# Two sample streams per core on four cores, in place of four streams on two

### What does this kernel compute?

```python
def gla_chunk(S, chunk):
    q, k, v, g = chunk
    b = jnp.cumsum(g, axis=1)
    b_last = b[:, -1]
    qg, kg, kd = q * jnp.exp(b), k * jnp.exp(-b), k * jnp.exp(b_last[:, None] - b)
    A = jnp.where(mask, jnp.einsum('bthd,bshd->bhts', qg, kg), 0.0)
    o = jnp.einsum('bhts,bshv->bthv', A, v) + jnp.einsum('bthd,bhdv->bthv', qg, S)
    S_new = jnp.exp(b_last)[..., None] * S + jnp.einsum('bshd,bshv->bhdv', kd, v)
    return S_new, o
# FFN: (silu(x @ w_gate) * (x @ w_up)) @ w_down
# outputs: y_prompt, y_sample, GLA state of the prompt, GLA states of the samples, SGU v rows of the samples
```

### What does the change do?

STREAMS goes from 4 to 2 and SAMPLE_CORES from 2 to 4. Each sample core now owns two streams, each in a block of 32 rows of which 16 are real and the rest zero; the masks leave the padding rows out of the states. State tensors, state products, key masks and updates are those of two streams. An update group of a head now fits one PSUM bank, so the wait of heads 2 and 3 on the first update goes. Cores 6 and 7 no longer repeat prompt roles. The SBUF place held back for the stage keeps its size. The host gathers the real rows of the padded outputs.

```diff
-STREAMS = 4
+STREAMS = 2
-SAMPLE_CORES = 2
+SAMPLE_CORES = 4
-        sb("rest_of_stage", [P, 2 * D + HEADS * STREAMS * DV])
+        sb("rest_of_stage", [P, HALF + 6 * BANK])
-        UPDATE_BANKS = ((banks[0], banks[1]), (banks[4], banks[5]), (banks[0], banks[2]), (banks[1], banks[3]))
+        UPDATE_BANKS = (banks[0], banks[4], banks[1], banks[3])
...
-                    bank = UPDATE_BANKS[h][j // 2]
                     dve.scalar_tensor_tensor(states[:, h, j, :], states[:, h, j, :], e_last[:, h, j + 1:j + 2],
-                                             bank[:, j % 2 * DV:(j % 2 + 1) * DV], ALU.mult, ALU.add).then_inc(upd_done, 1)
+                                             UPDATE_BANKS[h][:, j * DV:(j + 1) * DV], ALU.mult, ALU.add).then_inc(upd_done, 1)
...
                     pe.wait_ge(km_ready, SEGMENTS)
-                    if h >= 2:
-                        pe.wait_ge(upd_done, STREAMS)
                     for j in range(STREAMS):
-                        mm = pe.matmul(UPDATE_BANKS[h][j // 2][:, j % 2 * DV:(j % 2 + 1) * DV], k_masked[:, j, h * DH:(h + 1) * DH],
+                        mm = pe.matmul(UPDATE_BANKS[h][:, j * DV:(j + 1) * DV], k_masked[:, j, h * DH:(h + 1) * DH],
                                        v_rows[:, 1, h * DV:(h + 1) * DV], start=True, stop=True)
...
-def masks(sample):
+def masks(sample, length):
...
+    block = OWN // STREAMS
+    real = (row < OWN) | ((row - OWN) % block < (length if sample else block))
...
-    consts = np.stack([s == t, same & upto, same & after, after, fold, own_twice, upto], axis=1).astype(np.float32)
+    consts = np.stack([s == t, same & upto, same & after & real[:, None], after, fold, own_twice, upto], axis=1).astype(np.float32)
...
-        own = slice(OWN + j * block, OWN + (j + 1) * block)
+        own = slice(OWN + j * block, OWN + j * block + length)
...
-        x[2 * P - OWN:] = w["x_sample"][streams].reshape(OWN, d)
+            at = slice(j * block, j * block + length)
+            x[P + OWN + j * block:P + OWN + j * block + length] = w["x_sample"][streams][j]
```

More of the change, by code:

```diff
@@ L1410, in weight_stream @@
     return np.stack(chunks)
-def masks(sample):
+def masks(sample, length):
     s, t = np.arange(P)[:, None], np.arange(P)[None, :]
     row = np.arange(P)
-    segment = np.where(row < OWN, 0, 1 + (row - OWN) // (OWN // STREAMS) if sample else 1)
+    block = OWN // STREAMS
+    real = (row < OWN) | ((row - OWN) % block < (length if sample else block))
+    segment = np.where(row < OWN, 0, 1 + (row - OWN) // block if sample else 1)
     same = segment[:, None] == segment[None, :]
@@ L1421, in masks @@
     own_twice = (s >= OWN) & ((s == t) | (s == t + OWN))
-    consts = np.stack([s == t, same & upto, same & after, after, fold, own_twice, upto], axis=1).astype(np.float32)
+    consts = np.stack([s == t, same & upto, same & after & real[:, None], after, fold, own_twice, upto], axis=1).astype(np.float32)
     segments = np.zeros((P, 8), np.float32)
     segments[:OWN, 0] = 1
-    block = OWN // STREAMS
     for j in range(STREAMS):
-        own = slice(OWN + j * block, OWN + (j + 1) * block)
+        own = slice(OWN + j * block, OWN + j * block + length)
         segments[own if sample else slice(OWN, P), j + 1] = 1
@@ L1448, in core_inputs @@
         length = w["x_sample"].shape[1]
-        x[2 * P - OWN:] = w["x_sample"][streams].reshape(OWN, d)
+        block = OWN // STREAMS
         state = w["state_gla"][0, streams]
+        bias = np.zeros((groups, OWN), np.float32)
         for j in range(STREAMS):
-            at = slice(j * length, (j + 1) * length)
-            spatial[OWN + j * length:OWN + (j + 1) * length, :, at] = w_s[:, :length, :length].transpose(2, 0, 1)
-        bias = np.concatenate([b_s[:, :length]] * STREAMS, axis=1)
+            at = slice(j * block, j * block + length)
+            x[P + OWN + j * block:P + OWN + j * block + length] = w["x_sample"][streams][j]
+            spatial[OWN + j * block:OWN + j * block + length, :, at] = w_s[:, :length, :length].transpose(2, 0, 1)
+            bias[:, at] = b_s[:, :length]
     return {"x": x.reshape(2, P, d), "state": np.ascontiguousarray(state.transpose(2, 1, 0, 3)), "spatial": spatial,
@@ L1478 @@
         role = core % (PROMPT_CORES + SAMPLE_CORES)
-        cores.append(dict(common, **masks(role >= PROMPT_CORES), **core_inputs(w, role)))
+        cores.append(dict(common, **masks(role >= PROMPT_CORES, w["x_sample"].shape[1]), **core_inputs(w, role)))
     nc = bacc.Bacc("TRN2", target_bir_lowering=False, num_devices=1, dynamic_dma_scratch_size=8192)
@@ L1487, with sample_rows @@
     prompt, sample = range(PROMPT_CORES), range(PROMPT_CORES, PROMPT_CORES + SAMPLE_CORES)
+    length = w["x_sample"].shape[1]
+    def sample_rows(name):
+        return np.concatenate([got[c][name].reshape(STREAMS, OWN // STREAMS, -1)[:, :length] for c in sample])
     return (np.concatenate([got[c]["y_out"] for c in prompt]).reshape(w["x_prompt"].shape),
-            np.concatenate([got[c]["y_out"] for c in sample]).reshape(w["x_sample"].shape),
+            sample_rows("y_out").reshape(w["x_sample"].shape),
             got[PROMPT_CORES - 1]["state_out"][:, :, 0].transpose(1, 0, 2).reshape(1, 1, heads, dk, dv),
             np.concatenate([got[c]["state_out"].transpose(2, 1, 0, 3) for c in sample]).reshape(w["state_gla"].shape),
-            np.concatenate([got[c]["v_out"] for c in sample]).reshape((1,) + w["x_sample"].shape[:2] + (half_sgu,)))
+            sample_rows("v_out").reshape((1,) + w["x_sample"].shape[:2] + (half_sgu,)))
```

### What did one profiled run look like?

One profiled execution on the slowest core, in us unless ns is written; L12 is line 12 of the kernel. 1 busy time (PEld: TensorE's weight loads), 2 busy tenths in 40 slices (PEclk: granted clock), 3 DMA queues, 4 the chain that ended last, 5 costly groups with the idle time before them and its releaser, 6 DMA issues. The chain is left out here.

```text
span 985.0 us, 11621 instructions; the slowest of 8 cores (962.8 to 985.0 us)
## 1 busy us (share of the span) xinstructions
PE 927.9 (94%) x4738; PEld 763.0 (77%) x4738; DVE 703.5 (71%) x516; ACT 574.5 (58%) x475; POOL 70.4 (7%) x83
## 2 busy tenths in 40 slices
PE   5999999999999999899999999999799998998887
PEld 4999999999988777688777688776567875776666
DVE  6464454454465476987888888777788998988886
ACT  5443434334444571776666776666666656866674
POOL 2000000000000032110000000000004430000000
PEclk8999999999997998999999999999799889999999
DMA  9999655554554662999999999999999999999990
GB/s 287 288 331 338 212 193 174 196 185 139 204 174 138 212 208 69 296 266 320 336 339 345 334 337 342 340 334 337 339 334 340 257 313 319 346 341 334 329 368 24
DMA packets 39012, 268.90 MB, mean 273 GB/s; under 512 B 4976, under 2 KB 5248, under 8 KB 7536
## 3 DMA queue, kind: packets, MB, share of 16 engines
q1 hardware_dynamic: 36016, 257.33, 78.6%
q0 software_dynamic: 2944, 10.83, 4.1%
HBM read 265.00 MB, written 3.15 MB: 272 GB/s over the span
## 5 line engine op out<-in xcount | busy, mean ns | idle before, releaser
L549 DVE TENSOR_TENSOR wlo_sb<-raw_sb,whi_sb 128x2048 fp32r<-128x2048 f32 x245 | 567.6, 2329 | 220.6 <-ACT whi_sb L305 219.3
L305 ACT ACTIVATE whi_sb<-raw_sb 128x2048 fp32r<-128x2048 f32 x245 | 465.4, 1909 | 281.9 <-DMA raw_sb<-weights 134.7
L998 PE MATMUL bank<-whi_sb,xhi_sb 128*128 128x512 f32 (+1 forms) x376 | 152.1, 405 | 3.7 <-DVE xlo_sb L597 2.1
L999 PE MATMUL bank<-wlo_sb,xhi_sb 128*128 128x512 f32 (+1 forms) x376 | 148.8, 396 | 0.0
L1000 PE MATMUL bank<-whi_sb,xlo_sb 128*128 128x512 f32 (+1 forms) x376 | 148.6, 395 | 0.0
L1079 PE MATMUL bank<-xhi_sb,whi_sb 128*128 128x256 f32 x496 | 138.9, 280 | 0.0
L1081 PE MATMUL bank<-xhi_sb,wlo_sb 128*128 128x256 f32 x496 | 138.4, 279 | 0.0
L1080 PE MATMUL bank<-xlo_sb,whi_sb 128*128 128x256 f32 x496 | 138.4, 279 | 0.0
L998 PE MATMUL bank<-whi_sb,h_hi_sb 128*128 128x512 f32 x320 | 128.5, 402 | 4.5 <-DVE wlo_sb L549 4.1
L999 PE MATMUL bank<-wlo_sb,h_hi_sb 128*128 128x512 f32 x320 | 126.3, 395 | 0.0
L1000 PE MATMUL bank<-whi_sb,h_lo_sb 128*128 128x512 f32 x320 | 126.3, 395 | 0.0
(11 more groups left out here) (201 smaller groups left out, 756.2 us busy)
## 6 DMA issues: line engine op xcount, KB each, us to landing
raw_sb<-weights SPq DMA_DIRECT2D x244, 1024.0 KB, 27.2
z_sb<-norm_post POOLq DMA_DIRECT2D x4, 512.0 KB, 10.7
states_sb<-state POOLq DMA_DIRECT2D x1, 2048.0 KB, 24.3
state_out<-states_sb POOLq DMA_DIRECT2D x4, 512.0 KB, 15.2
ln_rows_sb<-sgu_ln_g POOLq DMA_DIRECT2D x6, 256.0 KB, 10.5
ln_rows_sb<-sgu_ln_b POOLq DMA_DIRECT2D x6, 256.0 KB, 14.9
x_sb<-x SPq DMA_DIRECT2D x2, 512.0 KB, 4.9
v_out<-v_sb POOLq DMA_DIRECT2D x1, 768.0 KB, 9.9
```

The costliest lines, as they stand in the source:

```text
L305: act.activation(whi[:, n % NHI, 0:width(n)], raw[n % NRAW][:, 0:width(n)], ACT.Copy).then_inc(w_hi, 1)
L549: dve.tensor_tensor(wlo[n % NRAW][:, 0:width(n)], raw[n % NRAW][:, 0:width(n)], whi[:, n % NHI, 0:width(n)].bitcast(F32), ALU.subtract).th ...
L998: pe.matmul(out, hi, w[0], start=start, stop=False)
L999: pe.matmul(out, hi, w[1], start=False, stop=False)
```

### How long did it take before?

| | us |
|---|---|
| median of 3 runs | 986.08 (983.3 to 987.53) |
| profiled execution, span of the slowest core (core 4) | 985.0 |
| spans of the eight cores | 962.8 to 985.0 |
| PE busy | 927.9 (94%) |
| VectorE busy (DVE) | 703.5 (71%) |
| ScalarE busy (ACT) | 574.5 (58%) |
| GpSimd busy (POOL) | 70.4 (7%) |
| HBM read / written by a core | 265.00 MB / 3.15 MB |

### What happened to the run time?

Change in run time: -0.82%.

The changed kernel took 978.31 us (median of 5 runs, 971.03 to 979.43) against 986.08 us before; the ratio is 0.9918 with a 95% interval of 0.9892 to 0.9944, which on 986.08 us is 8.1 us less (5.5 to 10.6). The forecast was 975 us in a range of 969 to 981: faster as forecast, inside the range, with a gain of about 8 us where the sum said 11.

A forecast was written before the change was run, and what follows sets the result against it. TensorE was taken to set the pace up to the GLA, the weight stream to bound most of what follows. Gains of 3.7, 4.2, about 1 and 2 us summed to 11 us: 975 us from 986.08, range 969 to 981.

The forecast's parts named there:

- The main cause: In the GLA, halved streams halve GpSimd's four state adds (11.34 us), ending near 365.5 us before VectorE's weight split loses much.
- The term for head 2: In the GLA, with adds of half the size, head 2 starts near 367.6 us, not 371.3: 3.7 us.
- The terms behind head 2: GLA up to the outputs' second turn: fewer state products 0.9 us, fewer update products 1.8, key masks and low clock 1.5.
- The low clock: In the GLA, a shorter low-clock spell, counted together with two key masks fewer at 1.5 us.
- The term behind the turn: Behind the second turn of the outputs, halved updates 2 and 3 give about 1 us.
- The store's 2 us: State stores of four times 256 KB, not 512, take 1 MB off a saturated stream: 3 us at 333 GB/s, 2 counted.
- The step that carries the gain to the end: Ending the GLA earlier restarts the weight stream that bounds most of what follows, so the gain should reach the end.
- The rival: After the GLA all eight cores fetch at once from slower memory; end unchanged or 988 us. Within 0.5%: 0.10; slower: 0.03.

### Why was the prediction right in direction and range, and its sum too large?

- **The main cause was right: the GpSimd adds.** They made 4.4 to 5.1 us of the 6.6 us that the GLA gained, as the next two runs have it, and the TensorE products the rest. Halving the streams cuts the four adds of the context state from 11.34 to 5.00 us. With the long adds alone put back into the changed kernel, 4.4 us of the 6.6 us gained in the GLA went again, and the gain in time fell from 7 to 8 us to 2.5 us (0.5 to 4.6). With the adds alone halved in the kernel before, the GLA was 5.1 us shorter: 3.4 us as head 2 started earlier, and 1.7 us as TensorE, with 0.26 us to wait in place of 3.63, kept a granted clock of 1.00 in all eight cores; before, with the long wait, one of eight kept it. The way there was right too: GpSimd and VectorE hold each other up, instruction by instruction. A weight split of 2.28 us took 4.15, a query copy of 0.18 us took 2.33, and TensorE waited 3.63 us for that copy.
- **The term for head 2 was nearly right.** The prediction had it start 3.7 us earlier, near 367.6 us and not 371.3; its queries were ready 3.4 us earlier in the mean of the cores (13.08 to 9.70 us, counted from the first copy of head 0's masked queries).
- **The terms behind head 2 were too large: 4.2 us counted, 2.9 measured.** Counted were 0.9 us for state products, 1.8 for update products and 1.5 for two key masks and a shorter stretch at the low clock, as if TensorE's chain stayed the longest. From head 2's queries to the second turn of the outputs (the transposes of heads 2 and 3) it went from 10.96 to 8.08 us. The 0.9 us were a slip that by luck offset part of this: the sixteen update matmuls in 3.62 us are eight products of two matmuls each, so four state products are worth 1.8 us and not 0.9. The trace has 1.89 us for a head's state products before and 1.03 after, 1.7 us less for two heads. Rightly added, the sum would have been near 12 us. What failed is the overlap. Here are core 7 before and core 0 after, both at a granted clock of 1.00:

```profile
371.35 0.70 PE L1283 MATMUL bank<-gate_buf_sb,q_parts_sb 128*128 128x256 f32 x2 [3.63 <-DVE q_parts_sb L786]
372.31 1.89 PE L1288 MATMUL bank<-states_sb,q_parts_sb 128*128 128x256 f32 x8
377.07 3.62 PE L1210 MATMUL bank<-v_rows_sb,k_masked_sb 128*128 128x256 f32 x16
380.52 0.60 PE L1295 MATMUL bank<-consts_sb,z_sb 128*128 128x128 f32 x4
```

```profile
366.23 1.03 PE L1285 MATMUL bank<-states_sb,q_parts_sb 128*128 128x256 f32 x4
367.67 0.70 PE L1280 MATMUL bank<-gate_buf_sb,q_parts_sb 128*128 128x256 f32 x2 [0.41 <-DVE q_parts_sb L785]
370.12 1.89 PE L1207 MATMUL bank<-v_rows_sb,k_masked_sb 128*128 128x256 f32 x8
372.48 0.65 PE L1292 MATMUL bank<-consts_sb,z_sb 128*128 128x128 f32 x4 [0.47 <-DVE z_sb L810]
```

TensorE has 3.45 us less work here (twice 0.86 us of state products, 1.73 of updates), but the turn comes only 2.0 us sooner behind head 2's queries (7.27 us and not 9.23). Now it stands still 0.41 us for head 3's queries and 0.47 us for VectorE's gated outputs ahead of the turn: the path had changed to the squares, the reciprocal root and the gating of heads 2 and 3. The two waits are 0.9 of the 1.5 us that did not come through; the rest is not told apart. The key masks gave nothing: with the adds short and TensorE's products at their old number, the turn starts 18.94 us behind the first copy of head 0's masked queries, with four masks as with two.

- **The low clock became shorter, and in most cores did not go.** The prediction read its rows from core 4, where the stretch of 370 to 375 us had a granted clock of 0.50, the lower of the two levels; core 7, at 1.00 in that stretch, turned its outputs 22.3 us behind that first copy, core 4 25.0 and the mean of the cores 24.0. After the change TensorE still waits 1.98 us ahead of head 2, and core 4 ran 365 to 370 us at 0.66 and core 0 at 1.00; their turns lie at 18.0 and 17.0 us, the mean at 17.8. Six of eight cores still fell to the low clock. Read against the cores at 1.00, it cost 1.7 us before and costs 0.8 after, so of the 2.9 us 0.9 are the clock.
- **The term behind the turn was right.** About 1 us was forecast for halved updates; the stretch from the second turn to the first gate product of the next FFN shrank from 34.27 to 33.30 us. The wait of heads 2 and 3 on the first update, which the change also takes out, had cost nothing: in core 4 before, the updates of heads 0 and 1 ended at 388.69 us, and the update products of head 2 started at 392.02 with no idle time ahead of them.
- **The store's 2 us were borne out in part, their size stays open.** Of the 3 us that 1 MB takes at 333 GB/s, 2 were counted. Halving the stores alone in the kernel before brought 1.2 us (3.3 faster to 1.1 slower), putting them back in the changed kernel cost 1.0 us with overlapping intervals; by mean spans the two are 2.1 and 0.6 us. The runs do not settle the size between zero and 2 us.
- **The step that carries the gain to the end held for the whole change.** An earlier restart of the weight stream was to arrive at the end in full. The GLA and the boundary behind it gained 7.2 us, and the time 8.1 us (5.5 to 10.6), in a second measurement 6.9 us (4.4 to 9.5). The rival, a shorter pause that merely meets slower memory, did not come about: 333 GB/s before and 336 after in the stretch of 440 to 630 us. For the halved adds in the kernel before, the median time showed 1.7 us of 5.1 (interval up to 4.1); in the four of its ten executions without a core at a granted clock under 0.955 it was 5.2 us, against the mean of 18 such executions of the kernel before, so there the carrying rests on four executions.

In place of 3.7 + 4.2 + 1 + 2 = 11 us the runs show 3.4 + 2.9 + 1.0 + about 1 = 8.3 us, of which the last term is not clear of zero. The miss of 2.6 us lies mostly in the terms behind head 2 (1.3 us) and the stores (about 1).

### What carries over to other kernels?

When an instruction on GpSimd and one on VectorE overlap and both touch SBUF, read their durations singly against undisturbed ones of the same form: a small copy that takes ten times as long is a wait, and its price is the other engine's instruction. Halving the GpSimd work then pays on TensorE, two engines away, if that copy releases it. Work taken away behind such a wait should be summed only up to the next engine's own chain. A product can be two matmuls in the trace, as here, and a low clock that the trace shows in one core should be looked up in the others before it enters the sum.

### What was not expected of the hardware?

The two engines alternate, rather than GpSimd running its adds through: the fourth add was ready at 366.70 us, just as the third ended, and yet let the waiting split through and took 4.39 us in place of 2.37. And more TensorE work left the clock steadier: with the old number of products in the changed kernel the wait ahead of head 2 fell from 1.98 to 0.26 us, core 4's granted clock from 365 to 375 us was 1.00, and all eight tails (from the first copy of head 0's masked queries to the first post-norm product) lay between 32.60 and 32.63 us; after the change alone they lay between 30.31 and 31.48. The kernel before with its adds halved agrees: 0.26 us ahead of head 2 and tails of 32.60 to 32.64 us. So of 1.95 us of products (18.93 us to the second turn there, 16.98 us in the changed kernel's core 0, at a clock of 1.00) six of eight cores gave up about 1 us to the low clock, and five of eight when the changed kernel was measured again.
